# Gate and up products of the first FFN layer in Strassen's form, seven products in four chunks

### What is the reference?

```python
def rmsnorm(x, g):
    xf = x.astype(jnp.float32)
    y = xf * lax.rsqrt(jnp.mean(jnp.square(xf), axis=-1, keepdims=True) + NORM_EPS)
    return (y * g.astype(jnp.float32)).astype(x.dtype)

def swiglu(u, w_gate, w_up, w_down):
    h = jax.nn.silu(u @ w_gate.astype(u.dtype)) * (u @ w_up.astype(u.dtype))
    return h @ w_down.astype(u.dtype)
...
    y = y * jax.nn.sigmoid(y @ glu_w.astype(f32) + glu_b.astype(f32))
...
    for i in range(DEPTH):
        j = i // N_MIXERS
        if i % N_MIXERS == 0:
            x = x + s5_mixer(rmsnorm(x, s5_norm[j]), s5_lambda_re[j], s5_lambda_im[j],
                             s5_log_step[j], s5_b_re[j], s5_b_im[j], s5_c_re[j], s5_c_im[j],
                             s5_d[j], s5_glu_w[j], s5_glu_b[j])
        else:
            x = x + retention_mixer(rmsnorm(x, ret_norm[j]), ret_w_qkvg[j], ret_gn_w[j], ret_w_o[j])
        x = x + swiglu(rmsnorm(x, ffn_norm[i]), ffn_w_gate[i], ffn_w_up[i], ffn_w_down[i])
    return rmsnorm(x, final_norm)
```

### What was edited?

The K = 1024 features are halved, the 512 tokens are halved, and the two column blocks are up and gate of one hidden tile. Strassen's form (Winograd's variant) then takes seven products of 256 tokens by 512 features by 128 columns for what were eight. Four blocks of the weights are sums (`t_raw`, made by VectorE; high part by ScalarE, low part by VectorE), three are raw (`r_hi` by ScalarE, `r_lo` by GpSimd). Sums of the tokens' side (`s3`, `s`) are made once, while the GLU's output tiles arrive. Partial results are carried between the products by ScalarE copies from one PSUM bank to another (the seeds), and VectorE adds the fifth product. The 22 hidden tiles are worked in chunks of 6, 6, 6 and 4 tiles; after each chunk, 4 down units of two output tiles add that chunk's part to x. A loop over units becomes a written-out list of 38 units (22 of kind S, 16 of kind D). The first sum of squares and its root are opened after unit 0 as before. The second FFN is as it was.

The core of the diff; left out are buffers, semaphores, weight loads, the splitting of tiles 0 to 3 and of down weights, and single steps of the two lists:

```diff
+CHUNKS = [(0, 6), (6, 6), (12, 6), (18, 4)]
+DOWN = 4
+HALF = SEQ // 2
+KH = KT // 2
+PART = KH * P
+def chunk_units():
+    out, q = [], 0
+    for c, (first, n) in enumerate(CHUNKS):
+        out += [("S", c, j, q + j // 2) for j in range(n)]
+        out += [("D", c, d, 0) for d in range(DOWN)]
+        q += n // 2
+    return out
...
-GLU_SPLIT_AT = (0, 2, 4, 7)
+GLU_SPLIT_AT = (0, 2)
...
+            def set_banks(layer, fed):
+                for b in (0, 1, 4):
+                    open_bank(b, FREE0[f"ffn{layer}"][b])
+                    pe.matmul(bank[b][:, :], fed[:, 0, 0:P], fed[:, 0, :], start=True, stop=True)
...
+                def terms(o, wh, wl, k, hi, lo, first, end):
+                    cols = slice(P * k, P * k + P)
+                    pe.matmul(o, wh[:, cols], hi, start=first, stop=False, skip_group_check=True)
+                    pe.matmul(o, wh[:, cols], lo, start=False, stop=False, skip_group_check=True)
+                    return pe.matmul(o, wl[:, cols], hi, start=False, stop=end, skip_group_check=True)
...
+                def late(k, n, fresh):
+                    if fresh:
+                        pe.wait_ge(late_split, 2 * KH * layer + 2 * k + n)
+                def p1(s, fresh):
+                    for k in range(KH):
+                        early(k, 1, fresh)
+                        mm = terms(z_bank(s)[:, 0:HALF], *raw(s, 1), k, a11_hi[:, k, :], a11_lo[:, k, :], k == 0, k == KH - 1)
+                    mm.then_inc(z_ready[s], 1)
+                def p5_part(s, ks, fresh):
+                    for k in ks:
+                        late(k, 2, fresh)
+                        mm = terms(bank[6 + s][:, 0:HALF], *summed(s, 1), k, s_hi[:, k, 0, :], s_lo[:, k, 0, :], k == 0, k == KH - 1)
+                        if k == KH - 1:
+                            mm.then_inc(p5_ready[s], 1)
+                def p6(s, ks, fresh):
+                    for k in ks:
+                        late(k, 2, fresh)
+                        mm = terms(z_bank(s)[:, 0:HALF], *summed(s, 2), k, s_hi[:, k, 1, :], s_lo[:, k, 1, :], False, k == KH - 1)
+                        if k == KH - 1:
+                            mm.then_inc(z_ready[s], 1)
+                def p2(s, ks, fresh):
+                    for k in ks:
+                        late(k, 1, fresh)
+                        terms(x_bank(s)[:, 0:HALF], *raw(s, 2), k, a2_hi[:, k, 0:HALF], a2_lo[:, k, 0:HALF], False, k == KH - 1)
+                def p7(s):
+                    for k in range(KH):
+                        early(k, 2, True)
+                        mm = terms(z_bank(s)[:, 0:HALF], *summed(s, 0), k, s3_hi[:, k, :], s3_lo[:, k, :], False, k == KH - 1)
+                    mm.then_inc(z_ready[s], 1)
+                def p3(s):
+                    for k in range(KH):
+                        mm = terms(y_bank_of(s)[:, 0:HALF], *raw(s, 0), k, s_hi[:, k, 2, :], s_lo[:, k, 2, :], False, k == KH - 1)
+                    mm.then_inc(bank_full[3 * s + 1], 1)
+                def p4(s):
+                    for k in range(KH):
+                        mm = terms(x_bank(s)[:, HALF:SEQ], *summed(s, 3), k, a2_hi[:, k, HALF:SEQ], a2_lo[:, k, HALF:SEQ], False, k == KH - 1)
+                    mm.then_inc(w_used[s], 1)
+                def hidden_unit(s, pair, c, q, fresh):
+                    free0 = FREE0[f"ffn{layer}"]
+                    seeds0 = 3 * (HT * layer + q)
+                    pe.wait_ge(r_lo_ready[s], HT * layer + q + 1)
+                    pe.wait_ge(w_lo_ready[s], pair + 1)
+                    open_bank(3 * s + 1, free0[3 * s + 1] + q)
+                    p1(s, fresh)
+                    open_bank(6 + s, wide_free(layer, c, q - sum(n for _, n in CHUNKS[:c]) // 2))
+                    if fresh:
+                        p5_part(s, range(KH - 1), True)
+                        pe.wait_ge(seeded[s], seeds0 + 1)
+                        p2(s, range(KH - 1), True)
+                        p6(s, range(KH - 1), True)
+                        p5_part(s, range(KH - 1, KH), True)
+                        p2(s, range(KH - 1, KH), True)
+                        p6(s, range(KH - 1, KH), True)
+                    else:
+                        p5_part(s, range(KH), False)
+                        pe.wait_ge(seeded[s], seeds0 + 1)
+                        p6(s, range(KH), False)
+                        p2(s, range(KH), False)
+                    pe.wait_ge(seeded[s], seeds0 + 2)
+                    p7(s)
+                    p3(s)
+                    pe.wait_ge(seeded[s], seeds0 + 3)
+                    p4(s)
+                def down_unit(s, pair, c, d):
+                    first, tiles = CHUNKS[c]
+                    fills = wide_free(layer, c, tiles // 2 + d)
+                    pe.wait_ge(w_lo_ready[s], pair + 1)
+                    steps = [(m, k) for m in range(2) for k in range(tiles)]
+                    if d == 0:
+                        steps = [(m, k) for m in range(2) for k in range(tiles - 1)] + [(m, tiles - 1) for m in range(2)]
+                    for m, k in steps:
+                        if k == 0:
+                            open_bank(6 + m, fills)
+                        pe.wait_ge(h_split, FT * layer + first + k + 1)
+                        at = 256 * k + P * m
+                        mm = product(bank[6 + m][:, :], s, slice(at, at + P), hid_hi[:, k, :], hid_lo[:, k, :], k == 0, k == tiles - 1)
+                        if k == tiles - 1 and m == 0:
+                            mm.then_inc(bank_full[6], 1)
+                    mm.then_inc(w_used[s], 1)
...
+            def raw_high(layer, n):
+                _, c, j, q = UNITS[n]
+                s, pair = n % 2, PAIR0[f"ffn{layer}"] + n // 2
+                act.wait_ge(w_loaded[s], (pair + 1) * 16)
+                act.wait_ge(up_loaded[s], (HT * layer + q + 1) * 16)
+                if n:
+                    act.wait_ge(w_used[s], pair if j > 1 else pair - 2)
+                elif s:
+                    act.wait_ge(w_used[s], pair)
+                copy(r_hi[s][:, :], w_raw[:, s, PART:4 * PART]).then_inc(r_hi_ready[s], 1)
+            def sum_high(layer, n, half):
+                _, c, j, q = UNITS[n]
+                s, pair = n % 2, PAIR0[f"ffn{layer}"] + n // 2
+                act.wait_ge(t_ready[s], 2 * (HT * layer + q) + half + 1)
+                act.wait_ge(w_used[s], pair)
+                part = copy(w_hi[s][:, 2 * PART * half:2 * PART * half + 2 * PART],
+                            t_raw[:, 2 * half:2 * half + 2, :].rearrange("p b a -> p (b a)"))
+                if half:
+                    part.then_inc(w_hi_ready[s], 1)
...
+                for n, (kind, c, j, q) in enumerate(UNITS):
+                    s, pair = n % 2, PAIR0[f"ffn{layer}"] + n // 2
+                    if kind == "S":
+                        if is_s(n + 1):
+                            raw_high(layer, n + 1)
+                        else:
+                            down_high(layer, n + 1)
+                        seed(n, 1)
+                        if is_s(n - 2):
+                            hidden_high(n - 2)
+                        if is_s(n + 1):
+                            sum_high(layer, n + 1, 0)
+                        p5_copy(n)
+                        seed(n, 2)
+                        if is_s(n + 1):
+                            sum_high(layer, n + 1, 1)
+                        if is_s(n - 1):
+                            silu(n - 1)
+                        seed(n, 3)
+                        if n == 0:
+                            root(0)
+                        continue
+                    if j == 0:
+                        silu(n - 1)
+                        hidden_high(n - 2)
+                        hidden_high(n - 1)
+                    if j == 2 and is_s(n + 2):
+                        raw_high(layer, n + 2)
+                    if n + 1 == len(UNITS):
+                        split_weights(0, pair + 1)
+                    elif is_s(n + 1):
+                        sum_high(layer, n + 1, 0)
+                        sum_high(layer, n + 1, 1)
+                    else:
+                        down_high(layer, n + 1)
+                    if c == len(CHUNKS) - 1:
+                        for m in range(2):
+                            act.wait_ge(x_added, KT * (len(CHUNKS) * layer + c) + 2 * j + m + 1)
+                            u_high(1, 2 * j + m, next_gain)
+                            act.wait_ge(sum_done, KT + 1 + 2 * j + m + 1)
+                            square(2 * j + m)
+                split_weights(1, PAIR0["ret"])
...
+                if t == 5:
+                    raw_high(0, 0)
+                if t == 6:
+                    sum_high(0, 0, 0)
+                    sum_high(0, 0, 1)
                 act.wait_ge(x_new, t + 1)
-                u_high(0, t, V_FFN0)
+                if t < KH:
+                    early_high(0, t, V_FFN0)
+                else:
+                    late_high(0, t, V_FFN0)
```

(184 more changed lines are left out.)

159 lines of the change are left out of this document (146 added, 13 removed), and 3 rows, old and new, of the table fills.

### Where does the old version spend its time?

One profiled execution on the slowest core, in us unless ns is written; L12 is line 12 of the kernel. 1 busy time (PEld: TensorE's weight loads), 2 busy tenths in 40 slices (PEclk: granted clock), 3 DMA queues, 4 the chain that ended last, 5 costly groups with the idle time before them and its releaser, 6 DMA issues.

```text
span 1274.6 us, 16378 instructions
## 1 busy us (share of the span) xinstructions
PE 1240.5 (97%) x6469; PEld 1031.8 (81%) x6469; DVE 671.5 (53%) x771; ACT 463.7 (36%) x493; POOL 64.5 (5%) x84
## 2 busy tenths in 40 slices
PE   3899999999999999999999999999999999999997
PEld 3778888888888888888888888888888888888886
DVE  8997754443444444646655465643454444444443
ACT  6555443233333333333343333422333333332232
POOL 5940000000000000000000000000000000000000
PEclk9999999999999999999999999999999999999999
DMA  5663333333323334323232133233232323323331
GB/s 116 153 123 100 99 100 99 99 99 99 99 68 90 92 91 138 108 66 108 67 99 94 45 107 99 66 99 98 67 124 77 102 92 99 99 68 91 95 109 66
DMA packets 143376, 121.31 MB, mean 95 GB/s; under 512 B 5528, under 2 KB 135632, under 8 KB 143312
## 3 DMA queue, kind: packets, MB, share of 16 engines
q1 hardware_dynamic: 141680, 118.23, 30.3%
q10 hardware_dynamic: 1664, 2.62, 1.0%
HBM read 114.29 MB, written 2.10 MB: 91 GB/s over the span
## 4 chain that ended last, share of the span: by engine, by line
PE 93%; POOL 3%; DVE 1%; ACTq 1%; ACT 1%; DMA 0%; issue 0%; SPq 0%; DVEq 0%; POOLq 0%
PE bank L738 27%; PE bank L740 27%; PE bank L739 27%; PE bank L836 2%; PE bank L837 2%; PE bank L838 2%; ACTq L443 1%; PE bank L865 1%; PE bank L866 1%; PE bank L864 1%; PE bank L634 1%; PE bank L875 1%; POOL s_pool_tmp L1699 1%; POOL s_seg_tmp L1699 0%; ACT w_raw L929 0%; PE bank L849 0%
## 5 line engine op out<-in xcount | busy, mean ns | idle before, releaser
L738 PE MATMUL bank<-u_hi,w_hi 128*128 128x512 f32 x960 | 374.9, 390 | 0.0
L740 PE MATMUL bank<-u_hi,w_lo 128*128 128x512 f32 x960 | 373.6, 389 | 0.0
L739 PE MATMUL bank<-u_lo,w_hi 128*128 128x512 f32 x960 | 373.5, 389 | 0.0
L1213 DVE TENSOR_TENSOR w_lo<-w_raw,w_hi 128x2048 fp32r<-128x2048 f32 x112 | 256.5, 2291 | 167.0 <-ACT w_hi L929 166.9
L929 ACT ACTIVATE w_hi<-w_raw 128x2048 fp32r<-128x2048 f32 x112 | 214.0, 1911 | 318.3 <-PE bank L740 314.9
L738 PEld LDWEIGHTS bank<-u_hi,w_hi 128*128 128x128 f32 x960 | 180.2, 188 | 37.9 <-issue 0.6
L739 PEld LDWEIGHTS bank<-u_lo,w_hi 128*128 128x128 f32 x960 | 180.2, 188 | 37.5 <-issue 0.5
L740 PEld LDWEIGHTS bank<-u_hi,w_lo 128*128 128x128 f32 x960 | 180.2, 188 | 37.4
L738 PE MATMUL bank<-h_hi,w_hi 128*128 128x512 f32 x352 | 136.9, 389 | 0.0
L739 PE MATMUL bank<-h_lo,w_hi 128*128 128x512 f32 x352 | 136.9, 389 | 0.0
L740 PE MATMUL bank<-h_hi,w_lo 128*128 128x512 f32 x352 | 136.9, 389 | 0.0
(11 more groups left out here) (230 smaller groups left out, 1320.1 us busy)
## 6 DMA issues: line engine op xcount, KB each, us to landing
w_raw<-in_ret_w_qkvg_dram SPq DMA_DIRECT2D x24, 1024.0 KB, 5.0
w_raw<-in_ffn_w_gate_dram SPq DMA_DIRECT2D x22, 1024.0 KB, 5.1
w_raw<-in_ffn_w_up_dram SPq DMA_DIRECT2D x22, 1024.0 KB, 5.1
w_raw<-in_ffn_w_down_dram SPq DMA_DIRECT2D x32, 704.0 KB, 4.2
w_raw<-in_ret_w_o_dram SPq DMA_DIRECT2D x8, 1024.0 KB, 5.1
w_raw<-in_s_glu_w_dram SPq DMA_DIRECT2D x4, 1024.0 KB, 4.8
s<-in_x_dram ACTq DMA_DIRECT2D x8, 256.0 KB, 7.9
s_w<-in_x_dram SPq DMA_DIRECT2D x1, 2048.0 KB, 8.9
```

The costliest lines, as they stand in the source:

```text
L738: pe.matmul(o, w_hi[w][:, w_cols], hi, start=first, stop=False)
L739: pe.matmul(o, w_hi[w][:, w_cols], lo, start=False, stop=False)
L740: return pe.matmul(o, w_lo[w][:, w_cols], hi, start=False, stop=end)
L1213: dve.tensor_tensor(w_lo[s][:, :], w_raw[:, s, :], w_hi[s][:, :].bitcast(F32), ALU.subtract).then_inc(w_lo_ready[s], 1)
```

### How fast was the old version?

| | us |
|---|---|
| time, median of three runs | 1275.67 |
| lowest and highest run | 1275.51, 1276.12 |
| span of the profiled execution | 1274.6 |
| TensorE matmul busy (share of the span) | 1240.5 (97%) |
| TensorE weight load busy | 1031.8 (81%) |
| VectorE busy | 671.5 (53%) |
| ScalarE busy | 463.7 (36%) |
| GpSimd busy | 64.5 (5%) |
| idle of TensorE put down to a wait, longest | 7.4, in the S5 part |

### What was predicted before the run?

TensorE was taken to set the pace, through the spacing of matmul starts. Terms -21 + 17 + 5.5 + 0.5 = +2, plus about 1 for gaps and clock, gave 1279 us, range 1264 to 1293 (8 in 10).

### Did it help?

Change in run time: +2.0%.

The kernel became slower. After the change it takes 1300.76 us (median of four runs, 1299.74 to 1301.58), against 1275.59 us for the kernel before (median of four): ratio 1.0197, 95% interval 1.0183 to 1.0212, or 25 us.

A forecast was written before the change was run, and what follows sets the result against it.

The forecast's parts named there:

- The products gain 21 us: Gate and up of 22 hidden tiles: 84 matmuls of 256 columns (9.9 us) replace 48 of 512 (10.9), 21 us gained.
- GpSimd works beside them: Middle of a chunk: VectorE 7.8 us and ScalarE 6.5 of 9.9 fit, with GpSimd working beside them.
- The other chunk ends cost 0.5: Chunk ends other than the last: 0.5 us lost in the sum.
- The start loses 17: End of the GLU and first units: longer splitting on VectorE, late seeds, root and reciprocal delay TensorE, 17 us lost.
- 5 to 6 us at the last chunk: Last chunk's down units: VectorE 6.4 us against 5.4 of matmuls, plus hidden-tile and retention-weight waits, cost 5 to 6 us.
- The clock that may fall, with small gaps put at about 1 us,: Small gaps between the seven products and a TensorE clock that may fall after idle stretches add about 1 us.
- The way to the other side: Opening overlaps better (start 8 us) and the end costs 3: kernel faster, 1267 us; chance of faster by over 0.2% 0.35.

### Why was the prediction wrong?

The forecast was 1279 us with a range up to 1293; the kernel took 1300.8. The direction was right and the size of the loss was not: about 3 us were forecast and 25 came. Two steps failed: GpSimd's work was taken to run beside VectorE's at no cost, and the first three chunk ends were put at 0.5 us and cost 12.8.

**The main cause of the outcome.** The seven products gain 18.5 us of TensorE time, but at the start and at the chunk ends TensorE waits, nearly always for VectorE, alone or through ScalarE, and with the half clock behind such waits these edges cost 42 us. Of these, 20.4 lie ahead of and in the first unit, 12.8 in the first three down stages, 7.6 in the last and 1.3 in units next to them. With GpSimd's subtraction cut out, with no weight sums for the first unit and with its first seed issued earlier, the kernel took 1279.2 us and not 1300.8, while the products themselves ran at the same pace (60.50 us for six units, 60.47 before these edits). That kernel leaves work out, so it shows where the loss is, and not a time to be had: 21.5 of the 25 us came from these edges. About 3.5 us stayed in the first three down stages, in short pauses that no run tested. The 7.6 us of the last chunk were not touched by any run; there the trace alone names the waits.

**"The products gain 21 us" was nearly right.** It rested on 0.118 us between starts of 256-column matmuls; in long rows they come 0.120 apart, so a unit takes 10.08 us and not 9.9. The gain is 18.5 us with the sum of squares counted in, which moved into the first unit's 30.4, and 17.6 without it. The Trainium skill, page "TensorE: Matmul & The Clock Gate", section "Back-to-back issue gap", gives about 131 ns for a matmul of 512 columns in a stream of weight loads and matmuls, and N / 2.4 + 2.5 ns for an isolated one at full clock. An estimate by the latter is 109 ns for 256 columns and 216 for 512. This kernel's streams show 120 and 227, and the measurement decides.

**"GpSimd works beside them" is the step that failed first.** The prediction let GpSimd's subtraction run beside VectorE at no cost. While GpSimd subtracts 1536 elements (3.5 us), an operation of VectorE with both inputs in SBUF waits for its end: rows of 0.7 and 1.8 us took 3.9 and 3.7. In the middle of a chunk this is harmless, for the unit keeps its 10.08 us with a 0.7 us row stretched to 3.3. At the edges it is not. With the subtraction cut to 16 elements the kernel took 1289.2 us, 11.6 less; of its first FFN 3.1 us came back at the start and 8.8 in the three chunk ends. This term was not in the sum at all.

**"The other chunk ends cost 0.5" was the largest mis-sized term.** They cost 12.8 us. The prediction looked at the wait for the last hidden tiles and at weights, and not at the bank of the last down unit, which is emptied by a scaling that VectorE reaches only after the next chunk's weight sums: TensorE waited 2.2 to 2.3 us there each time, and twice ran at half clock behind it. With the subtraction cut to 16 elements the wait at the first chunk end was 0.2 us and the three stages took 102.0 us in all (110.7 with GpSimd's subtraction, 97.9 for as many matmuls in the kernel before). With the subtraction moved from GpSimd to VectorE they still took 108.1 us, and the kernel 1297.3 us: what stands ahead of that scaling costs, be it blocked time or work.

**"The start loses 17" was right in kind and 3 us short.** It loses 20.4, or 19.5 after the 0.9 us that the sum of squares took before as well. The first unit was to open 7 us after the GLU and opened 9.4 after it. The collision added 3.1 us (without GpSimd's subtraction the unit opened 6.2 us after the GLU). Seeds, root and reciprocal together were put at 1 us, but products of tiles 4 to 6 wait 4.7 us for a seed that ScalarE's program issues only behind tile 7; how much of this the split of tile 7 would have taken anyway, no run tells by itself. Less token-side work for these tiles gave 1296.3 us, no weight sums for the first unit 1297.2 us: both are on the path, and each gives back only part of its length, since the next wait takes over.

**"5 to 6 us at the last chunk"** came out as 7.6: 29.40 us for 96 matmuls, with VectorE 24.8 us busy in it. TensorE waited there 1.3 us for the last hidden tile, 1.2 and 1.2 for the next down unit's low part, and 2.4 for that of the first retention weights; VectorE makes these three behind two scalings, two adds and two tiles of u. VectorE's load of 6.4 us for a down unit was counted right (6.3 to 6.4). The units were 6.9 us apart, with VectorE's own waits for ScalarE between its operations; no run tested this stage.

**The clock that may fall, with small gaps put at about 1 us,** was right in size as far as it can be seen. With TensorE's idle time filled, the granted clock of the start rose from 0.72 to 0.94. The whole kernel took 1.2 us less, which is not clear of the noise; its first FFN took 1.8 us less in the one execution that was profiled.

**The way to the other side**, a faster kernel at 1267 us, wanted a start of 8 us, with early products running while VectorE splits the late tiles. It did not happen: the start cost 20.4 us, and the early products waited for VectorE and for the seed.

### What carries over to other kernels?

When TensorE's work is cut in a tuned kernel, look first at the stage boundaries: what another engine must finish there, in its program order, before TensorE may go on. An average load that fits (VectorE was busy 7.6 of 10.1 us in the middle of a chunk here) says nothing of them. What TensorE waits for (the scaling that empties a bank, a seed) should be tried ahead of work for the next stage; here the seed was moved only together with two other edits, and the scaling in no run. And do not count GpSimd as a free second engine for two-input work: a VectorE row of 0.7 us took 3.9 beside GpSimd's 3.6. Moving the work to VectorE gave 3.5 us here, and taking it away 11.6: the move helps only where the work lands in VectorE's slack.

### What did the runs show of the hardware?

- A two-input operation of VectorE that begins while GpSimd subtracts waits for GpSimd's end, whichever operation it is: a row of 0.69 us took 3.87, and with that row gone the one that took its place in time took 3.88. Where VectorE was first, it kept its time and GpSimd's row grew: VectorE's at 162.87 us in the kernel after took its 1.22 us, and GpSimd's at 163.15 took 4.29 and not 3.5. Scalings that read one input from PSUM ran in 0.68 us beside GpSimd, and the next operation, with both inputs in SBUF, did not. GpSimd and VectorE in the kernel after:

```profile
185.87 3.52 POOL L2346 TENSOR_TENSOR r_lo<-w_raw,r_hi 128x1536 fp32r<-128x1536 f32 x1 [6.05 <-ACT r_hi L1153]
```

```profile
185.94 0.68 DVE L1938 TENSOR_TENSOR tmp<-bank,tmp 128x512 f32<-128x512 f32 x1
186.64 3.30 DVE L1952 TENSOR_TENSOR hid_lo<-tmp,hid_hi 128x512 fp32r<-128x512 f32 x1
```

  The Trainium skill, page "SBUF — State Buffer", section "Who interferes with whom", says that an instruction with at most one SBUF input does not contend outside the modes with two ports; these rows agree.
- GpSimd needs 3.5 us for a subtraction of 1536 elements that VectorE does in 1.75.
- After an idle time of 2.15, 2.33 and 2.25 us ahead of the last down unit the clock fell to half in chunks 1 and 2 and stayed full in chunk 3 (granted clock 0.95, 0.95 and 1.00 over these stages). In the kernel with less token-side work it fell after 2.12 and 2.15 and stayed full after 2.28, so these idle times alone do not tell which it will be. The last down unit took 9.8 us with the fall and 8.3 in the kernel whose idle time was filled, but there the next unit took 0.9 longer, waiting for VectorE, so 0.6 us was kept.
